# Routed encoder layer on one core: the V rows of three blocks are gathered by pick and added on VectorE, and dots stand between the steps of attention

**Trace summary.** One profiled execution on the slowest core, in us unless ns is written; L12 is line 12 of the kernel. 1 busy time (PEld: TensorE's weight loads), 2 busy tenths in 40 slices (PEclk: granted clock), 3 DMA queues, 4 the chain that ended last, 5 costly groups with the idle time before them and its releaser, 6 DMA issues.

```text
span 4080.6 us, 37744 instructions
## 1 busy us (share of the span) xinstructions
PE 3072.9 (75%) x12643; PEld 1691.7 (41%) x12643; DVE 2653.0 (65%) x6037; ACT 636.5 (16%) x1278; POOL 2194.6 (54%) x2074
## 2 busy tenths in 40 slices
PE   7997898787635774647373746566899999899997
PEld 5776543373212321212121212124656656666654
DVE  5447887866798637685858676779733335833567
ACT  5324224321111300101010110001100010100100
POOL 0013576734345644766575666566755555755555
PEclk9998899888867886778686868786899998799998
DMA  5348988979868988999898999898899999899998
GB/s 223 124 184 319 328 308 319 384 294 382 304 247 324 372 315 307 410 346 374 328 417 302 401 344 400 323 417 302 320 388 402 378 362 367 288 393 399 370 419 343
DMA packets 380641, 1379.99 MB, mean 338 GB/s; under 512 B 40992, under 2 KB 52640, under 8 KB 371872
## 3 DMA queue, kind: packets, MB, share of 16 engines
q0 software_dynamic: 294912, 1073.87, 68.7%
q1 hardware_dynamic: 73696, 290.07, 18.2%
q10 hardware_dynamic: 11840, 13.63, 0.9%
HBM read 1347.01 MB, written 30.41 MB: 338 GB/s over the span
## 4 chain that ended last, share of the span: by engine, by line
PE 39%; DVE 25%; DMA 14%; POOL 11%; issue 6%; ACT 3%; DVEq 2%; SPq 0%; ACTq 0%; POOLq 0%
PE ps L2826 9%; PE ps L2837 8%; DVE arena L1744 8%; PE ps L2580 6%; POOL arena L908 5%; DMA arena<-in_u,IDX 5%; POOL arena L892 4%; PE ps L2622 4%; DMA arena<-in_v,cols 3%; DMA arena<-in_v,IDXT 3%; PE ps L2811 3%; PE ps L2563 2%; PE ps L2383 2%; DVE arena L1625 2%; POOL arena L916 1%
## 5 line engine op out<-in xcount | busy, mean ns | idle before, releaser
L892 POOL DMA_INDIRECT arena<-in_u,IDX x768 | 844.4, 1099 | 1034.7 <-DVE arena L1744 594.7
L908 POOL DMA_INDIRECT arena<-in_v,IDXT x768 | 764.5, 995 | 425.0 <-issue 219.7
L1744 DVE SCALAR_TENSOR_TENSOR arena<-arena,ps 128x1024 f32<-128x1024 f32 x640 | 761.5, 1216 | 299.6 <-DMA arena<-in_u,IDX 236.4
L2580 PE MATMUL ps<-arena,ZB 128*32 128x512 f32 x3584 | 574.5, 772 | 492.6 <-DMA arena<-in_v,IDXT 472.2
L2622 PE MATMUL ps<-arena 128*128 128x512 f32 x1024 | 466.8, 611 | 22.1 <-DMA arena<-wp_scratch 20.8
L2837 PE MATMUL ps<-arena 128*128 128x512 f32 x1024 | 466.3, 599 | 17.5 <-DVE arena L1915 17.5
L1744 DVE SCALAR_TENSOR_TENSOR arena<-arena 128x1024 f32<-128x1024 f32 x384 | 456.7, 1219 | 26.3 <-DMA arena<-in_u,IDX 25.8
L2826 PE MATMUL ps<-arena 128*128 128x256 f32 x2048 | 467.5, 381 | 1.5 <-ACT arena L1280 0.8
L2580 PEld LDWEIGHTS ps<-arena,ZB 128*32 128x32 f32 x3584 | 118.0, 128 | 837.7 <-issue 819.5
L2826 PEld LDWEIGHTS ps<-arena 128*128 128x128 f32 x2048 | 385.2, 190 | 124.5 <-issue 78.2
L1915 DVE TENSOR_TENSOR arena<-arena 128x256 f32<-128x256 f32 x128 | 54.2, 424 | 521.8 <-ACT arena L1288 521.8
(11 more groups left out here) (251 smaller groups left out, 3265.1 us busy)
## 6 DMA issues: line engine op xcount, KB each, us to landing
arena<-in_items SPq DMA_DIRECT2D x64, 1024.0 KB, 8.2
arena<-in_ut SPq DMA_DIRECT2D x128, 512.0 KB, 6.9
arena<-in_v SPq DMA_DIRECT2D x128, 512.0 KB, 6.6
arena<-in_u,IDX POOLq DMA_INDIRECT x768, 6.7
arena<-in_v,IDXT POOLq DMA_INDIRECT x768, 6.8
arena<-in_w_out SPq DMA_DIRECT2D x20, 512.0 KB, 7.4
arena<-x_scratch SPq DMA_DIRECT2D x17, 512.0 KB, 6.5
wp_scratch<-arena ACTq DMA_DIRECT2D x16, 512.0 KB, 13.7
```

The source lines that it names most:

```text
L892: g.indirect_dma_start(out=u_slot[U_SLOT[n]], out_offset=None, in_=a["u"], in_offset=bass.IndirectOffsetOnAxis(ap=IDX[b][:, k:k + 1], axis ...
L908: g.indirect_dma_start(out=v_slot[V_SLOT[group] * GROUP + quad], out_offset=None, in_=a["v"], in_offset=bass.IndirectOffsetOnAxis(ap=IDXT[ ...
L1744: v.scalar_tensor_tensor(out=u, in0=u, scalar=1.0, in1=h_at(b), op0=ALU.mult, op1=ALU.mult, accum_out=DOT[b % 2][:, k:k + 1])\
L2580: ins = t.matmul(ACC[32 * quad:32 * quad + 32, half * BANK:(half + 1) * BANK], ZB[:, z + quad * ZW:z + quad * ZW + 32], v_slot[V_SLOT[n] * ...
```

**Starting point.**

| what | value |
|---|---|
| time, median of 3 runs | 4085.38 us (4078.98 to 4093.21) |
| profiled execution, its time | 4082.4 us |
| its span, first to last instruction | 4080.6 us |
| busy: PE, DVE, ACT, POOL | 75%, 65%, 16%, 54% |
| mean granted clock of TensorE | 0.851 |
| memory traffic over the span | 338 GB/s |
| chain that ended last, PE, DVE, DMA, POOL | 39%, 25%, 14%, 11% |
| one issue of a V gather by pick (L916), mean from 2750 us on | 1234 ns |

**Task.**

```python
def block(args):                       # 128 tokens at a time
    xb, idx, g = args                  # idx: 128 experts of each token
    ub = jnp.take(u_tab, idx, axis=0)
    vb = jnp.take(v_tab, idx, axis=0)
    act = jax.nn.gelu(jnp.einsum('td,tkd->tk', xb, ub).astype(jnp.float32)) * g
    return jnp.einsum('tk,tkd->td', act.astype(xb.dtype), vb)
```

**Patch.** V rows of blocks 5, 6 and 7 are gathered by pick, into the eight V slots (two groups of four), and VectorE multiplies each by its gate and adds it to a running sum: blocks 5 and 6 to one sum, in ACC or in HS[0], block 7 to two. A group's slots are given back when its fourth row has been added, and a row is added when all four of its group have landed. `accumulate` no longer runs in windows 6 and 7. In these windows VectorE alternates one add of block w-1 with one dot of block w, dots up to four ahead. In windows 3 to 5 `attend` calls `upto` at four more places, so that dots stand between the short steps of a block's attention.

```diff
+BY_PICK = 5
-V_SLOT = [n % VG for n in range((NG - 1) * TT)]
+V_SLOT = [n % VG for n in range(NG * TT)]
 def window_groups(b):
-    return [(b - 1) * TT + tt for tt in range(TT if b < NG else 0)]
+    return [(b - 1) * TT + tt for tt in range(TT if b <= BY_PICK else 0)]
@@ gpsimd: gather_v
-                    tok = quad * 32 + tt
+                    tok, k = quad * 32 + tt, tt * GROUP + quad
+                    which = IDX[b][:, k:k + 1] if b >= BY_PICK else IDXT[b][:, tok:tok + 1]
                     g.indirect_dma_start(out=v_slot[V_SLOT[group] * GROUP + quad], out_offset=None, in_=a["v"],
-                                         in_offset=bass.IndirectOffsetOnAxis(ap=IDXT[b][:, tok:tok + 1], axis=0))\
+                                         in_offset=bass.IndirectOffsetOnAxis(ap=which, axis=0))\
                      .then_inc(v_load[V_SLOT[group]], 16)
...
-            for k in range(PICKS):
-                gather_last(k)
+            for tt in range(TT):
+                gather_v(NG - 1, tt)
@@ scalar: gelu
+                if b > BY_PICK:
+                    act.wait_ge(v_used, b * TT)
                 act.activation(ACTS, DOT[b % 2], ACT.Gelu_apprx_tanh).then_inc(gelu_ready, 1)
@@ vector: in place of add_last
+            def add_row(b, k):
+                group = b * TT + k // GROUP
+                which = k % 2 if b == NG - 1 else 1 - b % 2
+                total = (ACC, HS[0])[which]
+                row = v_slot[V_SLOT[group] * GROUP + k % GROUP]
+                v.wait_ge(v_load[V_SLOT[group]], 64 * turns(V_SLOT, group))
+                if k < 2 and (k == 0 or b == NG - 1):
+                    ins = v.tensor_scalar(total, row, ACTS[:, k:k + 1], None, ALU.mult)
+                else:
+                    v.wait_ge(*total_at[which])
+                    ins = v.scalar_tensor_tensor(total, row, ACTS[:, k:k + 1], total, ALU.mult, ALU.add)
+                if k % GROUP == GROUP - 1:
+                    ins.then_inc(v_used, 1)
+                    total_at[which] = (v_used, group + 1)
+                else:
+                    own[0] += 1
+                    ins.then_inc(dve_own, 1)
+                    total_at[which] = (dve_own, own[0])
@@ vector: attend
                 norm1(b)
+                upto(at["norm"] + 1 / 2)
                 h1(b)
...
                 row_max(b)
+                upto(at["soft"] + 1 / 2)
                 probs(b)
...
                 add_attention(b)
+                upto(at["x2"] + 1 / 2)
                 norm2(b)
-                upto(at["tr"])
+                upto(at["tr"] + 1 / 2)
                 h2(b)
@@ vector: the dense windows
             for w in WINDOW_LENGTH:
-                upto = walker(w)
+                walk = walker(w)
+                added[0] = 0
+                def upto(turn):
+                    if w <= BY_PICK:
+                        walk(turn)
+                        return
+                    n = min(PICKS, int(turn * TURN))
+                    while added[0] < n:
+                        if w < NG:
+                            dots_to(w * PICKS + min(PICKS, added[0] + 4))
+                        adds_to(w - 1, added[0] + 1)
```

More of the change, by code:

```diff
@@ L151 @@
 U_SLOT = []
-for _n in range((NG + 1) * PICKS):
+for _n in range(NG * PICKS):
     U_SLOT.append(min(u_ring(_n), key=lambda s: max((i for i in range(_n) if U_SLOT[i] == s), default=-1)))
-V_SLOT = [n % VG for n in range((NG - 1) * TT)]
+V_SLOT = [n % VG for n in range(NG * TT)]
 def former(slots, n):
@@ L1470, in _ @@
                 upto(1)
-                if w == NG:
-                    gelu(NG - 1)
+                if w > BY_PICK:
+                    gelu(w - 1)
                 final(w - 2)
@@ L1746, in pick, with adds_to @@
                  .then_inc(dot_ready, 1)
[L1748 to L1759, removed]
+            added = [0]
+            total_at = [(None, 0), (None, 0)]
+            def add_row(b, k):
[16 more added lines that the diff above has]
+                    total_at[which] = (dve_own, own[0])
+            def adds_to(b, n):
+                while added[0] < n:
+                    add_row(b, added[0])
+                    added[0] += 1
             picked = [0]
@@ L1765, in dots_to @@
                 while picked[0] < n:
[L1766 to L1769, removed]
+                    pick(picked[0] // PICKS, picked[0] % PICKS)
                     picked[0] += 1
@@ L2004, in final_add @@
             def final_add(b):
-                if b < NG - 1:
+                if b < NG:
                     v.wait_ge(v_used, (b + 1) * TT)
-                elif b >= NG:
+                    for at in total_at:
+                        if b >= BY_PICK and at[0] is not None:
+                            v.wait_ge(*at)
+                else:
                     v.wait_ge(vd_done.sem, vd_done.at(NK))
@@ L2014, in final_add @@
                 if b == NG - 1:
-                    v.wait_ge(dot_ready, (NG + 1) * PICKS)
                     link(v.tensor_tensor(x2_tile(b), x2_tile(b), HS[0], ALU.add))
-                v.tensor_tensor(x2_tile(b), x2_tile(b), HS[1] if b == NG - 1 else sums(b), ALU.add).then_inc(y_added, 1)
+                total = HS[0] if b == NG - 2 and b >= BY_PICK else sums(b)
+                v.tensor_tensor(x2_tile(b), x2_tile(b), total, ALU.add).then_inc(y_added, 1)
             def final_gain(b):
@@ L2046, in upto @@
                 def upto(turn):
-                    dots_to(b * PICKS + min(PICKS, int(turn * TURN)))
+                    dots_to(min(NG, b) * PICKS + (min(PICKS, int(turn * TURN)) if b < NG else 0))
                 return upto
@@ L2316, in _ @@
             for w in WINDOW_LENGTH:
-                upto = walker(w)
-                if w < NG:
+                walk = walker(w)
[5 more added lines that the diff above has]
+                    n = min(PICKS, int(turn * TURN))
+                    while added[0] < n:
+                        if w < NG:
+                            dots_to(w * PICKS + min(PICKS, added[0] + 4))
+                        adds_to(w - 1, added[0] + 1)
+                if w <= BY_PICK:
                     upto(1 / 3)
+                elif w < NG:
+                    dots_to(w * PICKS + 3)
                 scale_acts(w - 1)
-                upto(2 / 3)
                 final_add(w - 2)
+                if w > BY_PICK:
+                    v.wait_ge(a_ready, w)
                 for n, (turn, kind, i) in enumerate(steps_in(w)):
```

**Outcome.** Slower: a run takes 1.6% more time than it did.

| what | before | after |
|---|---|---|
| time, median (lowest to highest), 4 runs each | 4082.18 us (4078.90 to 4093.21) | 4146.43 us (4144.47 to 4154.84) |
| ratio, 95% interval | | 1.0157 (1.0132 to 1.0182) |
| span of the profiled execution | 4080.6 us | 4142.7 us |
| busy: PE, DVE, ACT, POOL | 75%, 65%, 16%, 54% | 73%, 71%, 15%, 52% |
| mean granted clock of TensorE | 0.851 | 0.831 |

What follows compares the result with a forecast made beforehand. From 2.8 ms on TensorE was taken to head the chain, with the DMA engines nearly full. The terms, 4085 + 80 + 45 - 35 - 15, gave about 4160 us, shaded to 4155, range 4070 to 4235.

Steps and rivals of the forecast that it cites:

- The builds: In the builds VectorE has no room: one more add each, 64 x 1.3, puts some 80 us on the path.
- The last window: Last block, two groups of four slots: about 2.3 us a row against 1.95, some 45 us lost over 128 rows.
- The chunk stretches: About 770 us of chunks lose TensorE's V sums; with transfers near their limit, the gain is 35 us.
- The steps of attention: Windows 3 to 5: dots between the steps fill short idle times of VectorE, saving 15 us.
- The way to the other side: Rival: transfers have more to give and builds hide part of their adds, ending near 4040 us; faster given 0.20.

**Why the prediction came out right, term by term.**

The kernel became slower, 4146 us against 4082, because the change gives VectorE about one add more for each build, and in the builds VectorE was nearly full already: busy 92% of the time before, against 34% in the chunks. The two build stretches grew from 249.3 to 318.7 us, with VectorE busy 98% of them, and with the adds of the two blocks cut to 8 of 1024 columns they took 249.6 us. The second cause is the last window, which grew from 252.1 to 296.3 us and took 247.3 us once block 7's V rows went into seven slots again, given back one by one. The gain of the chunk stretches, 53 us, made up for less than half of the two.

**The builds, forecast at +80 us, measured +69.** The mechanism held: three operations of 2.6 us and one dot of 1.3 us per build, and one more add of 1.284 us. The term took VectorE as full before. It had 20 us of idle time in the two stretches (112.9 busy of 120.8 us, 116.3 of 128.5), of which 6 are left, and 64 adds of 1.284 us less those 14 us make 68. The Trainium skill ("VectorE: DVE Perf Modes", the section on the TRN2 errata) gives (N+151)/0.96 ns for an fp32 add of two tensors of N columns, an estimate of 1224 ns for 1024 columns; the trace agrees for the comparison of 1024 columns in the builds, with 1217 ns before and 1214 ns after.

**The last window, forecast at +45 us, measured +44.** The forecast went round the ring: four issues, a landing, four adds, 19 us for eight rows, 2.3 us a row (by the division rather 2.4) against 1.95 before. The mechanism held: eight slots in two groups of four turned round more slowly than seven did alone. That the size came out is in part luck. In the turn read from the trace the last row of a group was there 6.8 us after its issue had ended, where 7 to 10 were reckoned; the turn took 17.4 us, and over the whole block a row took 2.17 us. Before it took 1.83 us, since the 1.95 had spread the 18 us without rows at the end of the window over the rows. Both figures of the forecast were too long by about as much, so their difference came out: 128 times 0.34 us is 44 us.

**The chunk stretches, forecast at -35 us, measured -53.** This is the term that was sized too small. The forecast read a DMA share of 0.98 at 385 GB/s as transfers near their limit. They were not: with TensorE's V sums away, the same bytes moved at 413 and 409 GB/s, and a whole window of 250 us at 419. What had held them was TensorE, busy 502 of 506 us in the first stretch before. The gain ends there: with VectorE freed of most of its adds these stretches stayed at 471 and 256 us, so VectorE's work is not what stops them. Both other limits are close: the transfers moved 417 to 419 GB/s over most of the first stretch, and no slice before or after shows over 420, while TensorE had no idle time at all for 180 us of it and then lost 8 of 160 us to waits that go back to V rows still on their way. No run raises one limit alone. The Trainium skill ("Perfetto Trace Analysis", Roofline) says that one active core can pull more than its share of 358 GB/s, up to its 16 DMA engines at about 435 GB/s; the trace agrees, with 419 to 420 GB/s in six slices after. By that page of the Trainium skill 385 GB/s leaves room.

**The steps of attention, forecast at -15 us, gave nothing.** The step that failed is that filling VectorE's short idle times there shortens the windows. With this part alone the kernel took 4090 us against 4084, the dense stage began at 2799.6 us instead of 2799.0, and the dots only waited 51 us longer for their rows, 295 us instead of 244: there the landing of the rows sets when a dot can run, wherever it stands in the order.

The forecast sum was +75 us and the measured one +62 to +64 us: the builds 11 us smaller and the chunks 18 us better than thought, less the 15 us that attention did not give. So the total is closer than its terms, because their errors run both ways; the last 5 us, by which 4160 was shaded to 4155, had no reason given.

**The way to the other side**, a kernel faster than before, was that the transfers have more to give and that the builds hide part of their adds. The first half came true, at 53 us. The second did not come true beyond the 14 us of idle time, and without both losses the kernel would indeed have been faster: with the adds of blocks 5 and 6 cut small, so that most of their sums are left out, and the last block's slots back, it took 4024 us, 1.5% less than before.

**What to carry to other kernels.**

Before work is moved from the engine at the head of the chain to one with 65% busy time, look at the receiver stage by stage: VectorE had two thirds of the chunk stretches free and 8% of the builds, and the rows were spread over both. A ring of slots is sized by its turn, from a slot given back to its next row used; giving back and waiting in groups of four cost more here than an eighth slot brought. A high DMA share is no proof of full transfers: compare the GB/s with the best slice of the same trace.

**What the runs showed of the hardware that was not expected.**

The DMA share counted 1.02 to 1.03 in the chunks after the change, at 409 to 419 GB/s, and 0.98 in those before, at 384 to 386 GB/s, so it grew by 4 to 5% where the rate grew by 6 to 9%, and it stood close to 1 before the transfers were full. An add with its running sum in PSUM costs the same as one in SBUF, 1285 against 1281 ns, but the plain multiplication by a gate that begins a sum took 1281 ns into PSUM and about 750 ns into SBUF (two of each).

In the builds TensorE was granted 0.50 of its clock, its lower level of 1.2 GHz, after the change, and 0.70 before, when the V sums ran between the builds. It did not matter for the time: with the adds cut small the clock was 0.50 and 0.53 as well, and the builds took 125 us a half, as before the change. There TensorE was busy 113.9 of 125.0 us, so they could not have become much shorter at that clock.
